# A trunk step on eight cores: tile work of ScalarE and VectorE skewed by a tile, keys turned eight to five products behind, norm products moved to tile 7 and past it

## The chip, the cores and the metric

The kernel runs on the eight cores of one Trainium2 chip. Each core runs the same program on its own rows and none waits for another. The metric is the device time of the slowest core in microseconds, the median of three runs.

## What is computed

One layer: an HGRN2 gated linear recurrence and a SwiGLU feed-forward, both behind an RMS norm and added to the stream, over 2048 prompt frames and 64 sample frames of 1024 features, in float32. Cut to what matters here:

```python
def _hgrn2(h, layer, state, w_in, lower_bounds, out_gain, w_out):
    q, f, i, g = jnp.split(h @ w_in, [nk, 2 * nk, 2 * nk + HG_HEADS * HG_DV], axis=-1)
    lb = jnp.cumsum(jax.nn.softmax(lower_bounds.astype(F32), axis=0), axis=0)[layer]
    fg = lb + (1.0 - lb) * jax.nn.sigmoid(f.astype(F32))
    k = 1.0 - fg
    logf = jnp.log(fg)
    o, state = _chunked_scan(_gla_chunk, state, (heads(q), heads(k), heads(i), heads(logf)), min(CHUNK, T))
    o = _rmsnorm(o.transpose(0, 2, 1, 3), out_gain).reshape(B, T, HG_HEADS * HG_DV)
    return (o * jax.nn.silu(g.astype(F32))).astype(h.dtype) @ w_out, state
...
h = _rmsnorm(x, norm_mix[layer])
x = x + mix
x = x + _swiglu(_rmsnorm(x, norm_ffn[layer]), ffn_w_gu[layer], ffn_w_down[layer])
```

## The kernel before

Each core owns 264 of the 2112 frames. To start its recurrence it needs the state that the frames before its own leave, so it works through up to 1792 preceding frames, in reversed order, in two passes; then it computes its own frames.

**First pass.** Seven blocks of 256 frames; a block has eight tiles of 128 gate features, so the tiles run from J = 0 to 55. For a tile TensorE makes a product of 24 matmuls (`forget`, by `three`, lines 357 to 360: eight slices of the frames x, each as high times high, high times low and low times high part). VectorE multiplies it by the norm (`normed`, line 1100: a "normed tile"), ScalarE takes the sigmoid in place (line 802), and VectorE scales it and runs the product scan (`decay`, lines 1106 and 1110). GpSimd subtracts neighbouring values of the scan (`decayed_keys`, lines 1488 and 1489: the keys), TensorE turns them by two transposes into one of two banks (`turn_keys`, line 399), and ScalarE keeps them, scaled by a turned column of the norm (`keep_keys_turned`, lines 810 and 817). Five banks hold products that are not normed yet, two hold turned keys, four buffers hold keys that are not turned.

**Beside it.** During a block the x of the next one is prepared: ScalarE splits off the high part (`x_high`, line 775), VectorE the low part (`x_low`, line 1088), two slices for a tile and engine in later blocks and four in block 0. ScalarE squares pairs of slices (`square_pair`, line 781), GpSimd adds the pairs and then the two halves (`add_pair`, lines 1470 and 1477), and TensorE sums over the features by a product with ones (`norm_sums`, line 376: the "norm product"). ScalarE turns that into the norm by a logarithm and an exponential, each with a load of its table (`norm`, lines 794 and 796). ScalarE and VectorE also split the eight weight pieces (lines 748 and 1067).

**Second pass.** From the turned keys and the frames (56 units of 12 matmuls, `key_sums`) the kernel builds the sum that the state comes from. The last five keys are turned and kept in its first units. Behind it come the core's own projections, scores, output and the feed-forward.

Every engine runs its own list in order, and semaphores order them. Where a step stands is set by written rules: `turned_after(J)` is the last key turned after product J, `turned_here(J)` the keys turned there, `NORM_AFTER` lists the products behind which the norm products stand, `NORM_SLOT` the tiles of ScalarE behind which it takes a norm, and `x_in_slot`, `pairs_in_slot` and `add_in_slot` say what of the next block stands in a tile.

Of the kernel before, what the change touches and what calls it, by code (L numbers as in the profile page):

```python
# [17 lines left out]
ALU = mybir.AluOpType  # L18
# [6 lines left out]
KT = D // P  # L25
# [11 lines left out]
NB = 256  # L37
TILES = NB // P
PRE = (NCORES - 1) * TB - DEC
BLOCKS = -(-PRE // NB)  # L40
# [30 lines left out]

def turned_after(J):

    return J - 6 if J < 16 else J - 5


NORM_AFTER = (2, 9, 15) + tuple(KT * b + 6 for b in range(2, BLOCKS - 1))
NORM_SLOT = (7, 15) + tuple(KT * b + 6 for b in range(2, BLOCKS - 1))
OWN_X_AT, PIECES_AT, OWN_NORM_AFTER = 2 * TOKENS + 2, 2 * TOKENS + 14, 2 * TOKENS + 9
OWN_LOADS = tuple(2 * TOKENS + AHEAD + 1 + 2 * r for r in range(RING))  # L80

# [1 line left out]
def x_in_slot(J):  # L83

    b, m = divmod(J, KT)
    if b == BLOCKS - 1:
        return ()
    if b == 0:
        return range(4 * (m - 2), 4 * (m - 1)) if m in (2, 3) else ()
    return range(2 * (m - 1), 2 * m) if 1 <= m <= 4 else ()  # L90


def pairs_in_slot(J):

    b, m = divmod(J, KT)
    if b == BLOCKS - 1:
        return ()
    if b == 0:
        return {3: (0,), 4: (1, 2), 5: (3,)}.get(m, ())
    return (m - 1,) if 1 <= m <= 4 else ()  # L100


def add_in_slot(J):

    b, m = divmod(J, KT)
    first = 4 if b == 0 else 2
    return m - first + 1 if b < BLOCKS - 1 and first <= m < first + KT // 2 - 1 else None


# [10 lines left out]
def hybrid_layer(nc, x_pre, x_own, x_tok, w_all, small, state_in, y_t, state_mid, state_end,  # L120
# [180 lines left out]
    def turned_here(J):  # L301

        return range(max(turned_after(J - 1) + 1, 0), turned_after(J) + 1)
# [49 lines left out]
    with nc.Block() as block:  # L353

        @block.tensor
        def _(pe):
# [13 lines left out]
            def norm_sums(b):  # L370

                pe.wait_ge(pair_added, KT // 2 * (b + 1))
                if b > 0:

                    pe.wait_ge(ln_done, b)
                pe.matmul(bank[NORM_BANK][:, 0:NB], ones[:], ssq_pre[:], start=True, stop=True).then_inc(norm_done, 1)  # L376

            def forget(b, m):
# [363 lines left out]
        def _(act):  # L742
            act_fn = nc.scalar.activation

            def forget_weights_high(i):

                act.wait_ge(w_staged[i % RING], 16 * (i // RING + 1))
                act_fn(wf_hi[:, i], w_stage[:, i % RING], ACT.Copy).then_inc(wf_hi_ready, 1)
# [55 lines left out]
            def keep_keys_turned(J):  # L804

                b, m = divmod(J, KT)
                if m == 0:
                    g = turn(b, -1)
                    act.wait_ge(t_done, g + 1)
                    act_fn(rstd_col[:, TILES * b:TILES * (b + 1)],  # L810
                           bank[T_BANK[g % 2]][:, 0:NB].rearrange("p (i n) -> p i n", i=TILES)[:, :, 0], ACT.Copy).then_inc(t_kept, 1)
                    act.wait_ge(t_kept, g + 1)
                g, half, at = turn(b, m), m // 4, m % 4 * P
                act.wait_ge(t_done, g + 1)
                for i in range(TILES):
                    t = TILES * b + i
                    op = act_fn(kraw[:, half, t, at:at + P], bank[T_BANK[g % 2]][:, i * P:(i + 1) * P], ACT.Copy, scale=rstd_col[:, t:t + 1])
                op.then_inc(t_kept, 1)
# [47 lines left out]
            forget_weights_high(5)  # L866
            norm(0)
            forget_weights_high(6)
            forget_weights_high(7)
            for J in range(KT * BLOCKS):  # L870
                b, m = divmod(J, KT)
                sigmoid(J)
                for k in x_in_slot(J):
                    x_high(b + 1, k)
                for p in pairs_in_slot(J):
                    square_pair(b + 1, p)
                for turned in turned_here(J):
                    keep_keys_turned(turned)
                if b == BLOCKS - 1 and 1 <= m < KT - 1:
                    keys_high(0, 2 * m - 2)  # L880
                    keys_high(0, 2 * m - 1)
                if b == BLOCKS - 1 and m >= KT - AHEAD:
                    frames_high(m - (KT - AHEAD))
                if J in NORM_SLOT:
                    norm(NORM_SLOT.index(J) + 1)
# [177 lines left out]
        def _(dve):  # L1063
            def forget_weights_low(i):

                dve.wait_ge(wf_hi_ready, i + 1)
                nc.vector.tensor_tensor(wf_lo[:, i], w_stage[:, i % RING], wf_hi[:, i].bitcast(F32), ALU.subtract).then_inc(wf_lo_ready, 1)
# [13 lines left out]
            def x_low(b, k):  # L1081

                dve.wait_ge(x_hi_ready, KT * b + k + 1)
                if b < BLOCKS:
                    hi, lo, src = x_pre_hi[:, b % 2, k], x_pre_lo[:, b % 2, k], x_raw[:, k * NB:(k + 1) * NB]
                else:
                    hi, lo, src = x_hi[:, k], x_lo[:, k], x_own_raw[:, k * TB:(k + 1) * TB]
                nc.vector.scalar_tensor_tensor(out=lo, in0=src, scalar=gmix[:, k:k + 1], in1=hi.bitcast(F32),  # L1088
                                               op0=ALU.mult, op1=ALU.subtract).then_inc(x_lo_ready, 1)

            def normed(b, m):

                J = KT * b + m
                dve.wait_ge(f_done, J + 1)
                if m == 0:
                    dve.wait_ge(rstd_ready, b + 1)

                if J >= 2:
                    dve.wait_ge(scan_ready, J - 1)
                nc.vector.tensor_tensor(fn[:, J % 2], bank[F_BANK[J % len(F_BANK)]][:, 0:NB], rstd_pre[:, b % 2], ALU.mult).then_inc(fn_ready, 1)  # L1100
# [49 lines left out]
            for J in range(KT * BLOCKS):  # L1150
                b, m = divmod(J, KT)
                normed(b, m)
                if J >= 1:
                    decay(J - 1)
                if J < 2:
                    forget_weights_low(KT - 2 + J)
                for k in x_in_slot(J):
                    x_low(b + 1, k)
                if b == BLOCKS - 1 and 1 <= m < KT - 1:
                    keys_low(0, 2 * m - 2)  # L1160
                    keys_low(0, 2 * m - 1)
                if b == BLOCKS - 1 and m >= KT - AHEAD:
                    frames_low(m - (KT - AHEAD))
# [290 lines left out]
        def _(pool):  # L1454
# [10 lines left out]
            def add_pair(b, p):  # L1465

                pool.wait_ge(pair_squared, KT // 2 * b + p + 1)
                if p > 1:
                    pool.wait_ge(pair_added, KT // 2 * b + p - 1)
                nc.gpsimd.tensor_tensor(xsq_pre[:, 0], xsq_pre[:, 0], xsq_pre[:, p], ALU.add).then_inc(pair_added, 1)  # L1470
                if p < KT // 2 - 1:
                    return
                pool.wait_ge(pair_added, KT // 2 * b + KT // 2 - 1)
                if b > 0:

                    pool.wait_ge(norm_done, b)
                nc.gpsimd.tensor_tensor(ssq_pre[:], xsq_pre[:, 0, 0:NB], xsq_pre[:, 0, NB:2 * NB], ALU.add).then_inc(pair_added, 1)  # L1477

            def decayed_keys(J):
# [217 lines left out]
```

## Time and profile before

| | |
|---|---|
| median of 3 runs | 729.52 us (728.58 to 738.94) |
| the profiled execution | 729.68 us, span 727.9 us |
| spans of the eight cores | 723.5 to 727.9 us |
| TensorE busy | 701.4 us, 96% |
| VectorE, ScalarE, GpSimd busy | 425.0, 378.8, 152.7 us |
| chain that ended last | TensorE 80%, VectorE 6%, GpSimd 4%, ScalarE 3%, DMA 3% |

The span is that of the slowest core, from its first to its last instruction. In the rows PE is TensorE, PEld its weight load, DVE VectorE, ACT ScalarE, POOL GpSimd. A matmul's end is modelled, so neighbouring matmuls overlap in the rows and a float32 matmul of one pass pair is shown as two records.

### The profile page before, as it was taken

To read this page: it belongs to the slowest core of one execution; us is meant where nothing else is said; L and a number is where in the kernel's file an instruction comes from. 1 tells how busy PE (TensorE), PEld (TensorE's weight loads), DVE (VectorE), ACT (ScalarE), POOL (GpSimd) and SP (SyncE) were. 2 spreads that over 40 slices of the span, in tenths; PEclk is the share of its full clock that TensorE was granted. 3 is DMA by queue.
4 is the path that set the end of the run, shared out by engine and by line. 5 is a ranking of instruction groups with operands and counts; after the bars stand their busy time and mean duration, and the time that the engine had idled before them with its cause. 6 is when DMAs were issued, how large, how long until landed. Compare 5 with 4: busy or idle time off the path is not lost.

```text
span 727.9 us, 12888 instructions; the slowest of 8 cores (723.5 to 727.9 us)
## 1 busy us (share of the span) xinstructions
PE 701.4 (96%) x5172; PEld 667.7 (92%) x5172; DVE 425.0 (58%) x671; ACT 378.8 (52%) x671; POOL 152.7 (21%) x261
## 2 busy tenths in 40 slices
PE   7978989989899999999999999999999999999998
PEld 7968989989898888788899999999999999999998
DVE  5759557467585244165237777735776656665442
ACT  6647755666555344275146453247668444444331
POOL 2448445354332000040000000000032222222000
PEclk9989999999999999999999999999999999999999
DMA  8314011030004322853425433532855655654661
GB/s 232 116 59 112 6 59 53 8 116 1 1 30 131 100 90 72 236 171 103 143 59 174 118 91 109 176 120 63 264 142 193 210 174 177 184 181 140 209 189 52
DMA packets 28284, 88.52 MB, mean 122 GB/s; under 512 B 3408, under 2 KB 4432, under 8 KB 27152
## 3 DMA queue, kind: packets, MB, share of 16 engines
q1 hardware_dynamic: 27648, 85.59, 38.3%
q0 software_dynamic: 576, 2.10, 0.9%
q8 instruction: 41, 0.67, 0.4%
q14 instruction: 19, 0.16, 0.1%
HBM read 85.28 MB, written 3.18 MB: 122 GB/s over the span
## 4 chain that ended last, share of the span: by engine, by line
PE 80%; DVE 6%; POOL 4%; ACT 3%; DMA 3%; issue 2%; SPq 0%; DVEq 0%; POOLq 0%; ACTq 0%
PE bank L358 23%; PE bank L359 23%; PE bank L360 23%; PE bank L512 4%; DVE cum L1110 2%; DMA xk_raw<-x_tok 2%; POOL xsq_pre L1470 2%; DVE fn L1106 2%; PE bank L497 1%; PE bank L399 1%; DMA x_raw<-x_pre 1%; POOL ssq_pre L1477 1%; PE bank L612 1%; PE bank L376 1%; PE bank L652 1%
## 5 line engine op out<-in xcount | busy, mean ns | idle before, releaser
L759 ACT ACTIVATE w_hi<-w_raw 128x1024 fp32r<-128x1024 f32 (+1 forms) x108 | 112.4, 1043 | 144.1 <-PE bank L360 106.2
L1073 DVE TENSOR_TENSOR w_lo<-w_raw,w_hi 128x1024 fp32r<-128x1024 f32 (+1 forms) x108 | 130.1, 1209 | 79.0 <-ACT w_hi L759 78.4
L358 PE MATMUL bank<-x_pre_hi,wf_hi 128*128 128x256 f32 x448 | 133.6, 298 | 2.7 <-DVE x_pre_lo L1088 1.6
L359 PE MATMUL bank<-x_pre_lo,wf_hi 128*128 128x256 f32 x448 | 128.8, 287 | 0.0
L360 PE MATMUL bank<-x_pre_hi,wf_lo 128*128 128x256 f32 x448 | 128.5, 287 | 0.0
L358 PE MATMUL bank<-h_hi,w_hi 128*128 128x264 f32 x352 | 100.6, 286 | 0.7 <-DVE w_lo L1073 0.7
L359 PE MATMUL bank<-h_lo,w_hi 128*128 128x264 f32 x352 | 99.7, 283 | 0.0
L360 PE MATMUL bank<-h_hi,w_lo 128*128 128x264 f32 x352 | 99.7, 283 | 0.0
L358 PEld LDWEIGHTS bank<-x_pre_hi,wf_hi 128*128 128x128 f32 x448 | 87.9, 196 | 3.1 <-issue 1.8
L358 PE MATMUL bank<-kt_hi,xk_hi 128*128 128x512 f32 x224 | 88.2, 394 | 0.8 <-DVE xk_lo L1121 0.8
L359 PEld LDWEIGHTS bank<-x_pre_lo,wf_hi 128*128 128x128 f32 x448 | 88.2, 197 | 0.0
L360 PEld LDWEIGHTS bank<-x_pre_hi,wf_lo 128*128 128x128 f32 x448 | 87.9, 196 | 0.0
L359 PE MATMUL bank<-kt_lo,xk_hi 128*128 128x512 f32 x224 | 87.3, 390 | 0.0
L360 PE MATMUL bank<-kt_hi,xk_lo 128*128 128x512 f32 x224 | 87.3, 390 | 0.0
L1121 DVE TENSOR_TENSOR xk_lo<-xk_raw,xk_hi 128x512 fp32r<-128x512 f32 x56 | 40.6, 731 | 78.0 <-ACT xk_hi L841 78.0
L841 ACT ACTIVATE xk_hi<-xk_raw 128x512 fp32r<-128x512 f32 x56 | 34.9, 629 | 70.6 <-PE bank L360 52.4
L358 PEld LDWEIGHTS bank<-h_hi,w_hi 128*128 128x128 f32 x352 | 66.3, 188 | 1.4 <-DVE w_lo L1073 0.9
L359 PEld LDWEIGHTS bank<-h_lo,w_hi 128*128 128x128 f32 x352 | 66.3, 188 | 0.0
L360 PEld LDWEIGHTS bank<-h_hi,w_lo 128*128 128x128 f32 x352 | 66.0, 188 | 0.0
L1100 DVE TENSOR_TENSOR fn<-bank,rstd_pre 128x256 f32<-128x256 f32 x56 | 23.6, 422 | 58.7 <-PE bank L360 43.9
L358 PE MATMUL bank<-x_hi,w_hi 128*128 128x264 f32 x192 | 55.1, 287 | 0.0
L359 PE MATMUL bank<-x_lo,w_hi 128*128 128x264 f32 x192 | 54.4, 283 | 0.0
(190 smaller groups left out, 1559.9 us busy)
## 6 DMA issues: line engine op xcount, KB each, us to landing
w_raw<-w_all SPq DMA_DIRECT2D x100, 512.0 KB, 3.7
xk_raw<-x_tok SPq DMA_DIRECT2D x56, 256.0 KB, 2.8
x_raw<-x_pre SPq DMA_DIRECT2D x6, 1024.0 KB, 6.4
w_stage<-w_all SPq DMA_DIRECT2D x8, 512.0 KB, 6.5
w_raw<-w_all SPq DMA_DIRECT2D x8, 384.0 KB, 3.2
x_own_raw<-x_own SPq DMA_DIRECT2D x1, 1056.0 KB, 6.9
x<-x_own SPq DMA_DIRECT2D x1, 1056.0 KB, 9.4
y_t<-y_out SPq DMA_DIRECT2D x8, 132.0 KB, 3.2
```

The costliest lines, as they stand in the source:

```text
L358: pe.matmul(out, sta_hi, mov_hi, start=start, stop=False, skip_group_check=loose)
L359: pe.matmul(out, sta_hi, mov_lo, start=False, stop=False, skip_group_check=loose)
L360: return pe.matmul(out, sta_lo, mov_hi, start=False, stop=stop, skip_group_check=loose)
L512: mm = pe.matmul(bank[G_BANK[m % 2]][:, 0:TB], lo if part == 2 else hi, x_lo[:, i] if part == 1 else x_hi[:, i], start=i == 0 and part == ...
L759: act_fn(w_hi[:, i % RING, 0:cols], w_raw[:, i % RING, 0:cols], ACT.Copy).then_inc(w_hi_ready, 1)
L841: act_fn(xk_hi[:, u % XK], xk_raw[:, u % XR], ACT.Copy).then_inc(xk_hi_ready, 1)
L1073: nc.vector.tensor_tensor(w_lo[:, i % RING, 0:cols], w_raw[:, i % RING, 0:cols], w_hi[:, i % RING, 0:cols].bitcast(F32), ALU.subtract).the ...
L1100: nc.vector.tensor_tensor(fn[:, J % 2], bank[F_BANK[J % len(F_BANK)]][:, 0:NB], rstd_pre[:, b % 2], ALU.mult).then_inc(fn_ready, 1)
L1106: nc.vector.tensor_scalar(fn[:, J % 2], fn[:, J % 2], oml[:, m:m + 1], lb[:, m:m + 1], ALU.mult, ALU.add).then_inc(f_ready, 1)
L1110: nc.vector.tensor_tensor_scan(cum[:, J % 2], fn[:, J % 2], zeros[:], carry[:, m:m + 1], ALU.mult, ALU.add).then_inc(scan_ready, 1)
L1121: nc.vector.tensor_tensor(xk_lo[:, u % XK], xk_raw[:, u % XR], xk_hi[:, u % XK].bitcast(F32), ALU.subtract).then_inc(xk_lo_ready, 1)
L1470: nc.gpsimd.tensor_tensor(xsq_pre[:, 0], xsq_pre[:, 0], xsq_pre[:, p], ALU.add).then_inc(pair_added, 1)
```

## The change

Four rules change, and with them the place of some instructions; one is added and one left out.
- Keys are turned eight products behind (before: six), then seven from tile 12, six from 18 and five from 24. ScalarE keeps them by a rule of its own, `kept_after`: from its tile 7 on it keeps what is turned up to three tiles further on in TensorE's order, later two, then one.
- Norm products 1 to 6 stand behind products 10, 16, 23, 31, 39 and 47 (before: 9, 15, 22, 30, 38, 46). GpSimd's additions stand a tile earlier (two in block 0). Norm product 0 is made as two products over the two halves of the added pairs, and the addition of the halves falls away in block 0.
- ScalarE splits x one tile ahead of VectorE's rule, and VectorE splits between the normed tile and the decay of the tile before; before, behind the decay.
- At the start the last weight pieces are split a little later.

```diff
--- before.py
+++ after.py
@@ -71,39 +71,44 @@
 
 def turned_after(J):
 
-    return J - 6 if J < 16 else J - 5
-
-
-NORM_AFTER = (2, 9, 15) + tuple(KT * b + 6 for b in range(2, BLOCKS - 1))
-NORM_SLOT = (7, 15) + tuple(KT * b + 6 for b in range(2, BLOCKS - 1))
+    return J - (8 if J < 12 else 7 if J < 18 else 6 if J < 24 else 5)
+
+
+def kept_after(J):
+
+    return min(J + (0 if J < 7 else 3 if J < 12 else 2 if J < 20 else 1), KT * BLOCKS - 1)
+
+
+NORM_AFTER = (2, 10, 16) + tuple(KT * b + 7 for b in range(2, BLOCKS - 1))
+NORM_SLOT = (7,) + tuple(KT * b + 7 for b in range(1, BLOCKS - 1))
 OWN_X_AT, PIECES_AT, OWN_NORM_AFTER = 2 * TOKENS + 2, 2 * TOKENS + 14, 2 * TOKENS + 9
 OWN_LOADS = tuple(2 * TOKENS + AHEAD + 1 + 2 * r for r in range(RING))
 
 
 def x_in_slot(J):
+
+    b, m = divmod(J, KT)
+    if not 0 <= b < BLOCKS - 1:
+        return ()
+    if b == 0:
+        return range(4 * (m - 2), 4 * (m - 1)) if m in (2, 3) else ()
+    return range(2 * (m - 1), 2 * m) if 1 <= m <= 4 else ()
+
+
+def pairs_in_slot(J):
 
     b, m = divmod(J, KT)
     if b == BLOCKS - 1:
         return ()
     if b == 0:
-        return range(4 * (m - 2), 4 * (m - 1)) if m in (2, 3) else ()
-    return range(2 * (m - 1), 2 * m) if 1 <= m <= 4 else ()
-
-
-def pairs_in_slot(J):
+        return {3: (0, 1), 4: (2, 3)}.get(m, ())
+    return (m - 1,) if 1 <= m <= 4 else ()
+
+
+def add_in_slot(J):
 
     b, m = divmod(J, KT)
-    if b == BLOCKS - 1:
-        return ()
-    if b == 0:
-        return {3: (0,), 4: (1, 2), 5: (3,)}.get(m, ())
-    return (m - 1,) if 1 <= m <= 4 else ()
-
-
-def add_in_slot(J):
-
-    b, m = divmod(J, KT)
-    first = 4 if b == 0 else 2
+    first = 2 if b == 0 else 1
     return m - first + 1 if b < BLOCKS - 1 and first <= m < first + KT // 2 - 1 else None
 
 
@@ -373,6 +378,10 @@
                 if b > 0:
 
                     pe.wait_ge(ln_done, b)
+                if b == 0:
+                    pe.matmul(bank[NORM_BANK][:, 0:NB], ones[:], xsq_pre[:, 0, 0:NB], start=True, stop=False)
+                    pe.matmul(bank[NORM_BANK][:, 0:NB], ones[:], xsq_pre[:, 0, NB:2 * NB], start=False, stop=True).then_inc(norm_done, 1)
+                    return
                 pe.matmul(bank[NORM_BANK][:, 0:NB], ones[:], ssq_pre[:], start=True, stop=True).then_inc(norm_done, 1)
 
             def forget(b, m):
@@ -866,16 +875,18 @@
             forget_weights_high(5)
             norm(0)
             forget_weights_high(6)
-            forget_weights_high(7)
             for J in range(KT * BLOCKS):
                 b, m = divmod(J, KT)
                 sigmoid(J)
-                for k in x_in_slot(J):
+                if J == 0:
+                    forget_weights_high(7)
+                for k in x_in_slot(J + 1):
                     x_high(b + 1, k)
                 for p in pairs_in_slot(J):
                     square_pair(b + 1, p)
-                for turned in turned_here(J):
-                    keep_keys_turned(turned)
+                for upto in range(kept_after(J - 1) + 1, kept_after(J) + 1):
+                    for turned in turned_here(upto):
+                        keep_keys_turned(turned)
                 if b == BLOCKS - 1 and 1 <= m < KT - 1:
                     keys_high(0, 2 * m - 2)
                     keys_high(0, 2 * m - 1)
@@ -1150,12 +1161,12 @@
             for J in range(KT * BLOCKS):
                 b, m = divmod(J, KT)
                 normed(b, m)
+                if 1 <= J < 3:
+                    forget_weights_low(KT - 3 + J)
+                for k in x_in_slot(J):
+                    x_low(b + 1, k)
                 if J >= 1:
                     decay(J - 1)
-                if J < 2:
-                    forget_weights_low(KT - 2 + J)
-                for k in x_in_slot(J):
-                    x_low(b + 1, k)
                 if b == BLOCKS - 1 and 1 <= m < KT - 1:
                     keys_low(0, 2 * m - 2)
                     keys_low(0, 2 * m - 1)
@@ -1467,13 +1478,12 @@
                 pool.wait_ge(pair_squared, KT // 2 * b + p + 1)
                 if p > 1:
                     pool.wait_ge(pair_added, KT // 2 * b + p - 1)
-                nc.gpsimd.tensor_tensor(xsq_pre[:, 0], xsq_pre[:, 0], xsq_pre[:, p], ALU.add).then_inc(pair_added, 1)
-                if p < KT // 2 - 1:
+                whole = b == 0 and p == KT // 2 - 1
+                nc.gpsimd.tensor_tensor(xsq_pre[:, 0], xsq_pre[:, 0], xsq_pre[:, p], ALU.add).then_inc(pair_added, 2 if whole else 1)
+                if whole or p < KT // 2 - 1:
                     return
                 pool.wait_ge(pair_added, KT // 2 * b + KT // 2 - 1)
-                if b > 0:
-
-                    pool.wait_ge(norm_done, b)
+                pool.wait_ge(norm_done, b)
                 nc.gpsimd.tensor_tensor(ssq_pre[:], xsq_pre[:, 0, 0:NB], xsq_pre[:, 0, NB:2 * NB], ALU.add).then_inc(pair_added, 1)
 
             def decayed_keys(J):
```

ScalarE, tiles 3 to 7 and the norm behind them, before. `fn` is the sigmoid in place, `xsq_pre` a square, `kraw` a kept key, `rstd_pre` the norm.

```order
24 L802 ACTIVATE fn<-fn 128x256
25 L781 ACTIVATE xsq_pre<-x_raw 128x512 x2
26 L802 ACTIVATE fn<-fn 128x256
27 L781 ACTIVATE xsq_pre<-x_raw 128x512
28 L802 ACTIVATE fn<-fn 128x256
29 L810 ACTIVATE rstd_col<-bank 128x2
30 L817 ACTIVATE kraw<-bank,rstd_col 128x128 x2
31 L802 ACTIVATE fn<-fn 128x256
32 L817 ACTIVATE kraw<-bank,rstd_col 128x128 x2
33 L794 ACT_TABLE_LOAD
34 L794 ACTIVATE rstd_pre<-bank,eps 128x256
```

The same place of ScalarE in the changed kernel, from tile 3 on.

```order
25 L811 ACTIVATE fn<-fn 128x256
26 L790 ACTIVATE xsq_pre<-x_raw 128x512 x2
27 L811 ACTIVATE fn<-fn 128x256
28 L790 ACTIVATE xsq_pre<-x_raw 128x512 x2
29 L811 ACTIVATE fn<-fn 128x256 x3
30 L819 ACTIVATE rstd_col<-bank 128x2
31 L826 ACTIVATE kraw<-bank,rstd_col 128x128 x6
32 L803 ACT_TABLE_LOAD
33 L803 ACTIVATE rstd_pre<-bank,eps 128x256
```

The column of the norm is now kept behind sigmoid 7, the last of the three in a row, and keys 0, 1 and 2 right behind it.

GpSimd from the key of tile 3 on, before. `k_dec` is a key, `xsq_pre` an addition of pairs, `ssq_pre` that of the halves.

```order
27 L1488 TENSOR_TENSOR k_dec<-carry,cum 128x1
28 L1489 TENSOR_TENSOR k_dec<-cum 128x255
29 L1491 COPY carry<-cum 128x1
30 L1488 TENSOR_TENSOR k_dec<-carry,cum 128x1
31 L1489 TENSOR_TENSOR k_dec<-cum 128x255
32 L1491 COPY carry<-cum 128x1
33 L1470 TENSOR_TENSOR xsq_pre<-xsq_pre 128x512
```

The changed kernel, from the key of tile 2 on.

```order
23 L1498 TENSOR_TENSOR k_dec<-carry,cum 128x1
24 L1499 TENSOR_TENSOR k_dec<-cum 128x255
25 L1501 COPY carry<-cum 128x1
26 L1482 TENSOR_TENSOR xsq_pre<-xsq_pre 128x512
27 L1498 TENSOR_TENSOR k_dec<-carry,cum 128x1
28 L1499 TENSOR_TENSOR k_dec<-cum 128x255
29 L1501 COPY carry<-cum 128x1
30 L1482 TENSOR_TENSOR xsq_pre<-xsq_pre 128x512
```

The first addition follows the key of tile 2, where it followed that of tile 4.

## Rows read from the trace of the kernel before

**Rows 1.** Cores: span and mean granted clock of TensorE.
```profile
core 0: 727.9 us, clock 0.991
```

**Rows 2.** Stretches, core 0: length, then each engine's busy time, granted clock, DMA share, GB/s.
```profile
420.00:728.00 308.00, 304.38 (x2561) 301.38 (x2560) 184.43 (x276) 146.36 (x209) 38.84 (x33) 1.00 0.51 158
```

**Rows 3.** Who waited for whom, TensorE, 0 to 245 us: total, times, longest.
```profile
PE bank L376 <- POOL ssq_pre L1477: 11.4, 7, 2.2
PE bank L399 <- ACT rstd_col L810: 4.9, 1, 4.9
PE bank L399 <- ACT kraw L817: 1.9, 2, 1.5
```

**Rows 4.** Timeline of TensorE: start, length, instruction, idle time before it and releaser.
```profile
21.80 0.70 PE L376 MATMUL bank<-ssq_pre,ones 128*128 128x256 f32 x2 [1.29 <-POOL ssq_pre L1477]
...
42.23 0.66 PE L399 MATMUL bank<-ident,k_dec 128*128 128x128 f32 x2 [4.92 <-ACT rstd_col L810]
...
99.01 1.22 PE L376 MATMUL bank<-ssq_pre,ones 128*128 128x256 f32 x2 [2.21 <-POOL ssq_pre L1477]
...
128.33 0.70 PE L376 MATMUL bank<-ssq_pre,ones 128*128 128x256 f32 x2 [2.21 <-POOL ssq_pre L1477]
```

**Rows 5.** Timeline of TensorE: product 7's first matmul, and two turned keys a tile apart.
```profile
34.19 0.36 PE L358 MATMUL bank<-x_pre_hi,wf_hi 128*128 128x256 f32 x1
...
107.19 0.38 PE L399 MATMUL bank<-ident,k_dec 128*128 128x128 f32 x2
...
110.28 0.38 PE L399 MATMUL bank<-ident,k_dec 128*128 128x128 f32 x2
```

**Rows 6.** Costliest groups of the page: busy, mean ns of one, idle before.
```profile
L359 PE MATMUL bank<-x_pre_lo,wf_hi 128*128 128x256 f32 x448 | 128.8, 287 | 0.0
```

**Rows 7.** Stretches of core 0 as in rows 2: the granted clock is third from last.
```profile
42.00:51.00 9.00, 8.73 (x52) 8.56 (x52) 4.48 (x5) 2.92 (x8) 6.16 (x11) 0.69 0.28 112
...
99.00:104.00 5.00, 4.99 (x28) 4.70 (x29) 0.51 (x1) 3.26 (x5) 0.88 (x3) 0.68 0.00 0
...
128.00:134.00 6.00, 5.67 (x33) 5.58 (x34) 1.17 (x3) 4.64 (x7) 1.15 (x4) 0.72 0.01 4
...
157.00:163.00 6.00, 5.29 (x43) 5.20 (x44) 2.60 (x5) 4.26 (x7) 1.53 (x4) 1.00 0.53 190
```

**Rows 8.** Timeline of ScalarE at the norm of block 2.
```profile
75.05 1.28 ACT L794 ACT_TABLE_LOAD   x1
...
78.13 0.42 ACT L796 ACTIVATE rstd_pre<-rstd_pre 128x256 f32<-128x256 f32 x1
78.56 1.28 ACT L802 ACT_TABLE_LOAD   x1
```

**Rows 9.** Timeline of VectorE: normed tiles 5 to 7, a scan, two splits of x.
```profile
39.52 0.42 DVE L1100 TENSOR_TENSOR fn<-bank,rstd_pre 128x256 f32<-128x256 f32 x1 [0.52 <-DVE cum L1110]
...
41.15 0.42 DVE L1100 TENSOR_TENSOR fn<-bank,rstd_pre 128x256 f32<-128x256 f32 x1
...
42.06 1.78 DVE L1110 TENSOR_TENSOR_SCAN cum<-fn,carry,zeros 128x256 f32<-128x256 f32 x1
43.95 0.42 DVE L1100 TENSOR_TENSOR fn<-bank,rstd_pre 128x256 f32<-128x256 f32 x1
...
85.69 0.86 DVE L1088 SCALAR_TENSOR_TENSOR x_pre_lo<-x_raw,consts,x_pre_hi 128x256 fp32r<-128x256 f32 x2
```

**Rows 10.** Timeline of GpSimd: additions, first and last DMA issue, a key's subtraction.
```profile
20.16 1.58 POOL L1477 TENSOR_TENSOR ssq_pre<-xsq_pre 128x256 f32<-128x256 f32 x1
...
42.03 1.27 POOL L1470 TENSOR_TENSOR xsq_pre<-xsq_pre 128x512 f32<-128x512 f32 x1
...
56.75 0.72 POOL L1516 DMA_DIRECT2D ret_out<-ret_in  x1
...
60.66 0.54 POOL L1519 DMA_DIRECT2D conv_zero<-zeros  x1
...
86.16 0.86 POOL L1489 TENSOR_TENSOR k_dec<-cum 128x255 f32<-128x255 f32 x1
```

## The prediction

> **What bounds the kernel now.** I read the cores first [rows 1]: the slowest of the eight spans 727.9 us. Then TensorE by stretch: in the last 308 us it is busy 304.38 us at full granted clock [rows 2], so that stretch can only shift. The rest is the first pass, tiles 0 to 55, ending at about 214 us. There the list of who waited for whom [rows 3] holds three groups on TensorE: 11.4 us over 7 norm products that wait for GpSimd's sums of squares, 4.9 us once for the first column of a turned norm, 1.9 us over two waits for kept keys. The timeline places them [rows 4]: norm product 0 at 21.80, turned key 1 at 42.23 after 4.92 us, and from 99.01 on a wait of 2.21 us in each block of eight tiles (four alike; 99.01 and 128.33 stand for them, 29.3 us apart). An undisturbed tile costs 3.09 us, from 107.19 to 110.28 [rows 5], so its 24 products start 0.13 us apart while each is shown 0.287 us long [rows 6]: a wait costs about 0.16 us more than shown, 1.6 us over ten. Last the granted clock [rows 7]: 0.69 of full over 9 us behind the 4.92 us wait, 0.68 over 5 and 0.72 over 6 us behind two of the 2.21 us waits, 1.00 behind a third. Half of full is the low level (1.2 against 2.4 GHz); one minus the mean clock, times the stretch, is 2.8 + 1.6 + 1.7 = 6.1 us.
>
> So at stake are 18.2 + 1.6 + 6.1 = 25.9 us, all in the first pass.
>
> **Part 1, norm product 0 from the two half sums.** The wait of 1.29 us [rows 4] goes, because the 1.58 us addition behind the pairs [rows 10] is no longer waited for; a second product comes, half of a 0.70 us row, 0.35 us. The norm of block 0 is ready some 1.2 us earlier.
>
> **Part 2, norm products a tile later and pair additions a tile earlier.** GpSimd's last sum for the next block moves from its tile 4 to its tile 3, TensorE's product from tile 6 to 7: two tiles, 6.2 us, against a wait of 2.21. In blocks 2 to 5 I cost what remains at 0.2 us together. What takes part of the margin: ScalarE now turns to a norm only after it has kept the keys turned one TensorE tile further on, 3.09 us later, and from there the norm takes 3.5 us from the table load at 75.05 to the end of the exponential at 78.55 [rows 8]. VectorE's first tile of a block then starts some 5.3 us behind TensorE. That is hidden while it is under four tiles, since five banks hold unnormed tiles (12.4 us).
>
> **Part 3, keys turned eight behind.** Key 1 now comes after product 9 instead of 7. It needs the norm's turned column kept, and ScalarE keeps it only in its tile 7, behind sigmoid 7, which needs VectorE's normed tile 7. Before, it stood in tile 6. So the question is when normed tile 7 is there. Before: 43.95 [rows 9]. The norm is 1.2 us earlier, and the first sigmoid no longer stands behind a second weight split of 1.0 us. Against that, all three pair additions now fall ahead of normed tile 7, where one did. What one costs is in rows 9: normed tiles start 1.63 us apart (39.52 to 41.15) without, 2.80 us (41.15 to 43.95) with one, since the scan at 42.06 takes 1.78 us, ending half a microsecond behind GpSimd's addition (42.03, 1.27 us) [rows 10]. Two more are +2.3 us. With 0.5 us for the latencies that the split of x used to cover (order: norm, split, decay), it comes to 43.95 - 1.2 - 1.0 + 2.3 + 0.5 = 44.5. The turn follows 1.08 us behind it, as 42.23 followed 41.15: 45.6. TensorE by then: product 7 started at 34.19 [rows 5]; less 1.1 for norm product 0 and 0.34 for the turns after product 6, which leave, it starts at 32.75; two products and two pairs of turns on, product 9 starts at 38.9 and ends at 41.9. **Wait at tile 9: about 3.5 us as the profile shows it.** Bounds: about 1 us, if the additions meet nothing (normed tile 7 then stands at 42.2), and the 4.9 us of before. I take 3.5, nearest the observed collisions. It is long enough that I let the clock fall behind it as it did at 42, 2.7 us (bounds 0 and 2.8).
>
> The Trainium skill speaks to this (SBUF - State Buffer, Who interferes with whom): VectorE instructions with two SBUF inputs and GpSimd instructions that read SBUF take turns at one port pair, and whichever comes second fully blocks. The scan at 42.06 behaves so. By that rule the splits of x (two SBUF inputs) would be blocked too, and the time would be that of rival B, not of the sum.
>
> **Part 4, two keys in one tile.** Keys 4 and 5 stand together after product 12, 11 and 12 after 18, 18 and 19 after 24. Two banks hold turned keys, so key 5 needs key 3 kept. Key 3 is kept behind the norm, a sigmoid with its table load of 1.28 [rows 8], two splits and its own turn: 3.5 + 1.3 + 0.4 + 0.9 + 0.6 = 6.7 us after key 2, itself turned after product 10; and key 2 itself is kept 0.6 us behind its turn, 7.3 in all; TensorE is back after two tiles of 3.09: wait **1.2 us**. Tile 19 repeats it for key 13 behind norm 2: **1.1 us**. At tile 24 key 17 has long been kept: 0.
>
> **Part 5, norm product 2 after tile 16.** Its sums stand behind GpSimd's eight DMA issues, from 56.75 to past 60.66 [rows 10], 4.5 us, then keys 8 to 11 and three additions. These now start only after scan 7, which waits for norm 1. Eight, nine, ten, eleven at 1.3 us, additions and sum 4.6, collisions 2 and the 0.9 us splits among the scans put the sum some 17.5 us behind normed tile 8, TensorE's tile 16 ends 15.8 us behind it: wait **1.6 us** (bounds 0 and 3). Before, it was one of the seven that sum to 11.4.
>
> **Costed at nothing.** The order of VectorE's split and decay in later blocks: decay is needed for a key five tiles on. ScalarE's splits of x a tile early: the x of the next block is issued some four tiles before ScalarE's first split of it, and in rows 3 TensorE waits for no x. GpSimd's wait for norm_done with b = 0 is passed by tile 4. The second pass: the same keys are turned and kept at its start; TensorE is busy there throughout, and ScalarE's last splits come about one tile later against a lead of four frame tiles. If that cover is gone, the most it costs is one tile, 3.1 us.
>
> **The sum.** Removed 25.9. Added: product 0.35; waits 3.5 + 1.2 + 1.6 + 1.1 + 0.2 = 7.6, their unseen part 0.8; clock 2.7; together 11.5. Gain 14.4. The profiled execution took 729.68 us (span 727.9), the median of three is 729.52, so I take the same time for both: **715.3 us**, 2.0% less.
>
> **Rivals.**
> A: the start is not held. GpSimd and VectorE slip past each other at tiles 2 to 4, or normed tile 7 is there when product 9 ends. Then 2.5 of the 3.5 us of wait and the 2.7 of clock are not paid: 710. For it: normed tile 5 at 39.52 followed a pause of 0.52 us that need not come again, and VectorE has no wait but its own chain. Against it: both additions in rows 9 and 10 met a scan.
> B: the norm waits survive. Before, a split of x never ran under a pair addition; now the split follows the normed tile, just where GpSimd adds. Two splits take 0.86 us beside a key's 0.86 us subtraction (85.69 and 86.16) [rows 9, 10], little more than alone. Held for a whole addition they cost up to 1.3 us in three tiles of each block; sums come 1 to 2 us later, and some 1.4 us of wait stand again in each of four blocks: 715.3 + 5.6 = 721. The skill's rule above gives this case.
> C: nothing. TensorE's lead is given back where the passes meet, because ScalarE and VectorE finish tile 55 and the first frames no sooner: 729. Against: behind it both have air, VectorE 184.43 and ScalarE 146.36 us of 308 [rows 2].
> D, slower: VectorE becomes the bound of the pass. Its own work for a block is eight tiles at 1.63, eight splits at 0.43 and three collisions at 1.17: 20.0 us. The norm's round (product, one more tile 3.1, key 0.6, norm 3.5, sigmoid 1.7, 0.6 to start) is 9.5; if the two lie end to end and not overlapped, a block takes 29.5 us, what it takes now (29.3). It decides once locks add over 2.3 us to a block; at 3 us more, six blocks cost 19 and the start gives 4 back: 744. Against: the banks let TensorE run on meanwhile.
>
> **How the numbers follow.** Forecast 0.51, A 0.22, B 0.19, C 0.05, D 0.03. The forecast's own spread is 711 to 719. The range takes in A with 2 us to spare and half of B: 708 to 721; beyond it lie half of B, C and D. Two per cent, about what a measurement of this kernel can tell from no change, is 14.6 us, a time of 714.9; my forecast lies on it. Faster by more: A and some four tenths of the forecast, 0.43. Within: 0.54. Slower: 0.03.
>
> **What would show it.** Step 1: no wait at norm product 0. Step 2: none over 0.5 us at norm products 3 to 6, full clock from 100 us on. Step 3: TensorE idle 3 to 4 us before turned key 1 at about 45.6, low clock behind it; if product 10 starts before 43, A holds. Step 4: waits near 1 us at tiles 12 and 19. Step 5: 1.6 us before norm product 2. Pass one ends near 200 us. The prediction is wrong if normed tile 7 is far from 44.5, or if a wait over 2 us stands in a later block.

## The result, and the profile after

The changed kernel takes **721.81 us** (median of 8 runs, 721.03 to 726.07) against 729.99 us for the kernel before on the same chip. The ratio is 0.989, 95% interval 0.986 to 0.9921: a gain of 8.2 us where 14.4 were forecast. The time lies 0.8 us above the range.

The profiled execution took 721.91 us. Its slowest core is now core 4, and its granted clock is the same as that of the slowest core before [rows 1]; the quickest core stands beside it here:

```profile
core 4: 720.2 us, clock 0.991
...
core 6: 715.2 us, clock 0.998
```

The last 308 us are as before, 304.38 us of TensorE in [rows 2] and 304.85 now, so the change is ahead of them:

```profile
412.00:720.00 308.00, 304.85 (x2568) 302.05 (x2566) 185.13 (x276) 146.37 (x209) 38.85 (x33) 1.00 0.52 158
```

The matmul itself is as it was, in the group that answers to [rows 6]:

```profile
L364 PE MATMUL bank<-x_pre_lo,wf_hi 128*128 128x256 f32 x448 | 128.9, 288 | 0.0
```

Who waited for whom on TensorE from 0 to 245 us, core 4, in the columns of [rows 3]:

```profile
PE bank L385 <- POOL ssq_pre L1487: 4.6, 3, 2.8
PE bank L363 <- DVE x_pre_lo L1099: 3.7, 1, 3.7
PE bank L408 <- ACT rstd_col L819: 3.5, 1, 3.5
PE bank L408 <- ACT kraw L826: 2.4, 2, 1.2
```

The norm products wait three times instead of seven, 4.6 us for 11.4; the turned column costs 3.5 for 4.9, the kept keys 2.4 for 1.9. Together 10.5 for 18.2. The first product's wait for x varies from core to core in both kernels (before, 1.6 us on core 0 and 3.4 on core 4).

The timeline of TensorE places them. These rows answer to [rows 4]:

```profile
46.75 0.66 PE L408 MATMUL bank<-ident,k_dec 128*128 128x128 f32 x2 [3.52 <-ACT rstd_col L819]
...
60.70 0.41 PE L408 MATMUL bank<-ident,k_dec 128*128 128x128 f32 x2 [1.17 <-ACT kraw L826]
...
76.24 0.90 PE L385 MATMUL bank<-ssq_pre,ones 128*128 128x256 f32 x2 [2.78 <-POOL ssq_pre L1487]
...
103.41 0.70 PE L385 MATMUL bank<-ssq_pre,ones 128*128 128x256 f32 x2 [1.49 <-POOL ssq_pre L1487]
...
129.59 0.70 PE L385 MATMUL bank<-ssq_pre,ones 128*128 128x256 f32 x2 [0.30 <-POOL ssq_pre L1487]
...
155.24 0.70 PE L385 MATMUL bank<-ssq_pre,ones 128*128 128x256 f32 x2
```

A wait of 1.19 us at tile 19 stands between the third and the fourth. From norm product 2 on each block loses less than the one before it. Before, norm product 2 waited 1.03 us, less than now, and each of the four behind it 2.21 us.

The granted clock, answering to [rows 7] (core 4, TensorE alone; the clock is third from last):

```profile
10.00:20.00 10.00, 8.63 (x59) 0.83 0.89 293
...
46.00:60.00 14.00, 12.78 (x82) 0.76 0.01 2
...
76.00:84.00 8.00, 7.76 (x50) 0.79 0.01 4
```

One minus the clock, times the stretch, is 1.7 + 3.4 + 1.7 = 6.8 us. Before it was 6.1 on the slowest core. The low level moved to behind other waits and did not become shorter. The first of the three cost nothing: products 0 and 1 take 7.37 us on this core (11.37 to 18.74) and 7.36 us on core 0 before (10.10 to 17.46), at full clock there but with a wait of 1.07 us for a weight piece between them. So 5.1 us count.

VectorE around normed tile 7, and then where splits of x and scalings meet GpSimd's additions, answering to [rows 9]:

```profile
45.67 0.42 DVE L1111 TENSOR_TENSOR fn<-bank,rstd_pre 128x256 f32<-128x256 f32 x1
...
65.00 3.17 DVE L1099 SCALAR_TENSOR_TENSOR x_pre_lo<-x_raw,consts,x_pre_hi 128x256 fp32r<-128x256 f32 x2
...
90.31 0.42 DVE L1111 TENSOR_TENSOR fn<-bank,rstd_pre 128x256 f32<-128x256 f32 x1
90.65 1.07 DVE L1099 SCALAR_TENSOR_TENSOR x_pre_lo<-x_raw,consts,x_pre_hi 128x256 fp32r<-128x256 f32 x2
91.64 0.40 DVE L1117 TENSOR_SCALAR fn<-fn,oml,lb 128x256 f32<-128x256 f32 x1
...
92.93 0.42 DVE L1111 TENSOR_TENSOR fn<-bank,rstd_pre 128x256 f32<-128x256 f32 x1
...
94.27 1.39 DVE L1117 TENSOR_SCALAR fn<-fn,oml,lb 128x256 f32<-128x256 f32 x1
...
97.87 1.37 DVE L1117 TENSOR_SCALAR fn<-fn,oml,lb 128x256 f32<-128x256 f32 x1
```

GpSimd at the same places, answering to [rows 10]:

```profile
64.68 0.61 POOL L1499 TENSOR_TENSOR k_dec<-cum 128x255 f32<-128x255 f32 x1
...
65.53 0.60 POOL L1499 TENSOR_TENSOR k_dec<-cum 128x255 f32<-128x255 f32 x1
...
66.22 1.27 POOL L1482 TENSOR_TENSOR xsq_pre<-xsq_pre 128x512 f32<-128x512 f32 x1
...
90.43 0.61 POOL L1499 TENSOR_TENSOR k_dec<-cum 128x255 f32<-128x255 f32 x1
...
93.94 1.55 POOL L1482 TENSOR_TENSOR xsq_pre<-xsq_pre 128x512 f32<-128x512 f32 x1
...
97.55 1.54 POOL L1482 TENSOR_TENSOR xsq_pre<-xsq_pre 128x512 f32<-128x512 f32 x1
...
102.37 0.99 POOL L1487 TENSOR_TENSOR ssq_pre<-xsq_pre 128x256 f32<-128x256 f32 x1
```

Read the two together. With GpSimd idle the scaling (line 1117) takes 0.40 us, as at 91.64; at 94.27 and 97.87, under the additions from 93.94 and 97.55, it takes 1.39 and 1.37. The pair of splits at 65.00 takes 3.17 us where 0.86 was the row before [rows 9]: behind its eight DMA issues GpSimd runs two keys and an addition without a pause, from 64.53 to 67.49.

Last, ScalarE at norm 2, answering to [rows 8]:

```profile
81.82 0.63 ACT L826 ACTIVATE kraw<-bank,rstd_col 128x128 f32<-128x128 f32 x2 [3.29 <-PE bank L408]
82.47 1.28 ACT L803 ACT_TABLE_LOAD   x1
...
85.55 0.42 ACT L805 ACTIVATE rstd_pre<-rstd_pre 128x256 f32<-128x256 f32 x1
```

The norm product stands at 76.24. ScalarE, free and idle, first waits 3.29 us for keys that TensorE turns only behind the next product, keeps them, and only then takes the norm.

### The profile page after: what moved, and what is told of

It reads as the page before. It is cut to its first block, busy times and chain, and to the rows that moved or that the text cites. A ratio compares the mean times of both kernels' runs of the same rounds, so it can differ in the third digit from the quotient of the medians.

```text
span 720.2 us, 12891 instructions; the slowest of 8 cores (715.2 to 720.2 us)
## 1 busy us (share of the span) xinstructions
PE 700.7 (97%) x5174; PEld 667.2 (93%) x5174; DVE 435.1 (60%) x671; ACT 378.8 (53%) x671; POOL 151.8 (21%) x260
## 4 chain that ended last, share of the span: by engine, by line
PE 80%; DVE 9%; ACT 4%; DMA 3%; issue 2%; POOL 1%; SPq 1%; DVEq 0%; ACTq 0%; POOLq 0%
PE bank L363 23%; PE bank L364 23%; PE bank L365 23%; PE bank L521 4%; PE bank L506 2%; DVE cum L1121 2%; DVE fn L1117 2%; DVE x_pre_lo L1099 2%; DMA xk_raw<-x_tok 2%; DMA x_raw<-x_pre 1%; PE bank L408 1%; ACT kraw L826 1%; DVE kt_lo L1126 1%; DVE fn L1111 1%; PE bank L621 1%
## 5 line engine op out<-in xcount | busy, mean ns | idle before, releaser
L365 PE MATMUL bank<-x_hi,w_lo 128*128 128x264 f32 x192 | 54.4, 283 | 0.0
```

The source lines that it names most:

```text
L365: return pe.matmul(out, sta_lo, mov_hi, start=False, stop=stop, skip_group_check=loose)
```

## The experiments

Eight kernels were run, each timed in three rounds beside the kernel before, which stood at 729.92 us in the first four and at 729.43 in the others. A gain over the changed kernel is the difference of the medians, from 721.81 us, which was measured beside a median of 729.99 us for the kernel before; the three medians of that one differ by up to 0.6 us, so a difference of that size shows nothing. All but the fifth are the changed kernel with the edit shown.

**1. GpSimd's additions a tile later**, where they stood before, the rest of the change left in.

```diff
-    first = 2 if b == 0 else 1
+    first = 3 if b == 0 else 2
```

> The changed kernel with GpSimd's pair additions one tile later again (from tile 3 in block 0, from tile 2 in later blocks). The changed kernel takes 721.8 us. Theory 'collisions at the start' (each pair addition ahead of normed tile 7 costs VectorE about 1.2 us): two instead of three stand ahead of it, so TensorE's wait before turned key 1 falls from 3.5 to about 2.3 us. Theory 'sums have no air' (the norm products of blocks 2 and 3 wait because the sums come late): their waits grow by a good tile's work of GpSimd, 2.8 to about 5 us and 1.5 to about 4, and one of 1 to 2 us comes back in blocks 4 to 6; in all about 728. Rival 'the sums have air': waits as they are, about 720.5.

Measured: 732.13 us, ratio 1.0032 (1.0019 to 1.0044): 10.3 us slower than the changed kernel, slower than the kernel before too. The waits on the slowest core:

```profile
PE bank L385 <- POOL ssq_pre L1487: 13.2, 5, 4.2
...
PE bank L408 <- ACT rstd_col L819: 2.5, 1, 2.5
```

The norm waits grow by 8.6 us and the wait for the column shrinks by 1.0, because only two additions now fall ahead of normed tile 7. The slowest core's clock is 0.986. So the rest of the change gains nothing without the earlier additions: it is 2.2 us slower than the kernel before in the same runs. I had expected 728, so I had set their price too low.

**2. VectorE splits x behind the decay**, as before.

```diff
-                for k in x_in_slot(J):
-                    x_low(b + 1, k)
                 if J >= 1:
                     decay(J - 1)
+                for k in x_in_slot(J):
+                    x_low(b + 1, k)
```

> The changed kernel with VectorE's split of x behind the decay again, as in the kernel before; nothing else. Theory 'the skew puts the splits under GpSimd's additions' (two splits took 3.17 us at 65.00 in the changed kernel, 0.86 in the kernel before): no pair of splits takes over 1.2 us, the sums of blocks 2 and 3 come 1 to 2 us earlier, the norm waits fall from 2.8 to about 1.5 and from 1.5 to about 0.5, in all 719.3. Rival 'GpSimd's addition meets whatever VectorE does then': the same time is lost on scans and decays, 721.8 within 0.7.

Measured: 717.16 us, ratio 0.9829 (0.9812 to 0.9846), 4.6 us better. No norm product from number 3 on shows a wait, though number 3 still starts only 0.05 us behind the end of its sum (100.05 for 100.00):

```profile
PE bank L408 <- ACT rstd_col L819: 3.1, 1, 3.1
...
PE bank L385 <- POOL ssq_pre L1487: 1.8, 1, 1.8
```

Where it comes from, the timeline of VectorE in this kernel says, at the tiles shown above of after:

```profile
88.19 0.42 DVE L1111 TENSOR_TENSOR fn<-bank,rstd_pre 128x256 f32<-128x256 f32 x1
...
88.96 0.75 DVE L1121 TENSOR_TENSOR_SCAN cum<-fn,carry,zeros 128x256 f32<-128x256 f32 x1
89.63 0.85 DVE L1099 SCALAR_TENSOR_TENSOR x_pre_lo<-x_raw,consts,x_pre_hi 128x256 fp32r<-128x256 f32 x2
90.40 0.41 DVE L1111 TENSOR_TENSOR fn<-bank,rstd_pre 128x256 f32<-128x256 f32 x1
...
94.39 1.81 DVE L1121 TENSOR_TENSOR_SCAN cum<-fn,carry,zeros 128x256 f32<-128x256 f32 x1
```

And GpSimd's key beside the splits of 89.63:

```profile
90.09 0.86 POOL L1499 TENSOR_TENSOR k_dec<-cum 128x255 f32<-128x255 f32 x1
```

Tiles start 2.21 us apart, where after has 2.62 (90.31 to 92.93), with the same four kinds of instruction. The additions still hold VectorE, now its scan (1.81 at 94.39) and once a pair of splits (1.85 at 91.84). So their holding did not go away. The 0.41 us have two parts. In after GpSimd's subtraction starts first (90.43, 0.61 us), and the splits behind it, at 90.65, take 1.07 us; here the splits start first (0.85 us), and the subtraction takes 0.86. That is 0.22 us for VectorE. The other 0.2 us stand behind the scan: the next normed tile starts 0.10 us after its end (90.21 and 90.31 in after), the splits start 0.08 us ahead of it (89.63 for 89.71). In the four tiles with splits the order is worth 0.26 to 0.41 us. From the end of norm 2 to the end of the sum for norm 3 after takes 17.4 us (85.97 to 103.36), this kernel 15.9 (84.11 to 100.00).

**3. GpSimd's eight DMA issues moved from tile 7 to the end of the pass.**

```diff
-                if J == KT - 1:
+                if J == KT * BLOCKS - 1:
```

> The changed kernel with GpSimd's eight DMA issues (4.3 us on its queue behind key 7) moved behind key 55, the last. Theory 'the issues make the sums of block 2 late': the wait before norm product 2 falls from 2.8 to about 1 us, the run of GpSimd's work that held VectorE's splits for 3.17 us is gone, 719.8. Rival 'VectorE sets the pace there' (norm 1 comes late and GpSimd waits for scans): 2.8 stays within 0.5, 721.8.

Measured: 717.73 us, ratio 0.9841 (0.9823 to 0.9859), 4.1 us better. Norm product 2 waits 1.50 us instead of 2.78, norm product 3 still 1.50. The first is worth 1.3 us. The low clock behind it is gone too: it is 1.00 from 72 to 86 us, where after loses 1.7. The product 0 of this core starts at 10.83 for 11.37, 0.5 us earlier; for the last 0.6 us I have no row.

**4. ScalarE takes a norm ahead of the keys that it keeps in that tile.**

```diff
+                if J in NORM_SLOT and J > 7:
+                    norm(NORM_SLOT.index(J) + 1)
                 for upto in range(kept_after(J - 1) + 1, kept_after(J) + 1):
+                    if J == 7 and upto == 10:
+                        norm(1)
                     for turned in turned_here(upto):
                         keep_keys_turned(turned)
...
-                if J in NORM_SLOT:
-                    norm(NORM_SLOT.index(J) + 1)
```

> The changed kernel with ScalarE's norms ahead of the keys that are turned a tile later: in tile 7 it keeps what is turned up to product 9, then takes the norm, then keeps the rest; in tiles 15, 23, 31, 39 and 47 the norm stands right behind the sigmoid. Theory 'the norm's round is the bound of the blocks' (ScalarE waited 3.29 us for a key turned after product 17 before it took norm 2, and VectorE 6.65 us for that norm): norm 2 is there about 5 us earlier, the wait of 1.2 us at tile 19 and that of 1.5 us before norm product 3 go, norm product 4 too; 718.5. Rival 'the sums are late for their own reasons': 721.8 within 0.7.

Measured: 714.46 us, ratio 0.9787 (0.9768 to 0.9807), 7.4 us better, more than twice what I gave it. The waits:

```profile
PE bank L408 <- ACT rstd_col L819: 3.5, 1, 3.5
PE bank L385 <- POOL ssq_pre L1489: 2.2, 1, 2.2
```

The waits for kept keys at tiles 12 and 19, the one at norm product 3 and that at 4 are all gone: 4.8 us with what norm product 2 no longer waits. The low clock behind the wait at tile 9 costs 1.8 us for 3.5 (0.92 from 40 to 62 us, where after has 0.84), which makes 6.5 of the 7.4. ScalarE in this kernel, at norm 2:

```profile
76.03 1.28 ACT L803 ACT_TABLE_LOAD   x1
...
79.11 0.42 ACT L805 ACTIVATE rstd_pre<-rstd_pre 128x256 f32<-128x256 f32 x1
```

The keys follow at 79.43. The norm product stands at 73.73, the norm is done at 79.53, 5.8 us behind it; in after it took 9.7 (76.24 to 85.97).

**5. The norm part alone**, put into the kernel before: the later norm products, the earlier additions with ScalarE's squares ahead of them, and the halves of norm 0, with keys turned six behind and no skew. Its core (the two-product form of norm 0 is that of the change):

```diff
-NORM_AFTER = (2, 9, 15) + tuple(KT * b + 6 for b in range(2, BLOCKS - 1))
-NORM_SLOT = (7, 15) + tuple(KT * b + 6 for b in range(2, BLOCKS - 1))
+NORM_AFTER = (2, 10, 16) + tuple(KT * b + 7 for b in range(2, BLOCKS - 1))
+NORM_SLOT = (7,) + tuple(KT * b + 7 for b in range(1, BLOCKS - 1))
...
-    first = 4 if b == 0 else 2
+    first = 2 if b == 0 else 1
```

> The kernel before with only the norm part of the change: norm products a tile later, pair additions a tile earlier (two in block 0), ScalarE's squares with them, norm product 0 over the two halves; keys still six and five products behind, no skew of ScalarE or VectorE. The kernel before takes 729.9 us, the changed one 721.8. Theory 'the gain is the norm part's, and the skew gives some of it back': the four waits of 2.21 us go, the first of 1.29 too, the wait before turned key 1 stays near 5 us (a second pair addition now meets VectorE ahead of it), no pair of splits is held; 719, faster than the full change. Rival 'the norm part needs the skew': waits of 1 us and more before norm products 3 to 6 stay, 724 or more.

Measured: 722.16 us, ratio 0.990 (0.9879 to 0.9921): as much as the whole change, though 3 us more than I had expected of it: the wait for the column, which I had put near 5 us, is 7.7. No norm product waits at all. The waits for keys in their place:

```profile
PE bank L403 <- ACT rstd_col L814: 7.7, 1, 7.7
PE bank L403 <- ACT kraw L821: 6.0, 2, 4.6
```

That is 13.6 us of waits for keys against 5.9 in after, and after has 4.6 us of norm waits that this kernel has not. So what this kernel lacks, the longer lag and the orders that came with it, took 7.7 us of waits for keys away and gave 4.6 of norm waits back. That the norm waits come from the orders is shown by experiments 2 and 4, where most of them go; that the other waits went by the lag is not shown, as no run changes the lag by itself. From product 0's start to the last norm product after is 2.9 us quicker (169.5 for 172.4); it then waits 0.8 us for a frame split of VectorE where the passes meet, which this kernel does not, and its slowest core started 1.0 us later. For the last 1.1 us I have no row. In the medians all that is left is 0.35 us, too little to tell from none.

This kernel also shows what a norm product costs that truly waits for nothing. Here stand its last two, then the last one of after, then GpSimd's sum that this one follows:

```profile
157.39 0.59 PE L380 MATMUL bank<-ssq_pre,ones 128*128 128x256 f32 x2
...
182.77 0.59 PE L380 MATMUL bank<-ssq_pre,ones 128*128 128x256 f32 x2
```

```profile
180.91 0.70 PE L385 MATMUL bank<-ssq_pre,ones 128*128 128x256 f32 x2
```

```profile
179.85 1.00 POOL L1487 TENSOR_TENSOR ssq_pre<-xsq_pre 128x256 f32<-128x256 f32 x1
```

A block takes 25.38 us here (157.39 to 182.77) and 25.67 in after (155.24 to 180.91), though no wait is shown in either. After's norm product starts 0.06 us behind the end of the sum (180.85): it did wait, and the modelled end of the matmul ahead of it covers the 0.29 us. Before, a block took 27.87 us (157.71 to 185.58), 2.49 more than 25.38, with 2.21 shown. So a wait at a norm product costs 0.28 us more than its row says.

**6. ScalarE keeps ahead from tile 5**, not from tile 7.

```diff
-    return min(J + (0 if J < 7 else 3 if J < 12 else 2 if J < 20 else 1), KT * BLOCKS - 1)
+    return min(J + (0 if J < 5 else 3 if J < 12 else 2 if J < 20 else 1), KT * BLOCKS - 1)
```

> The changed kernel with ScalarE's keeping of keys three tiles ahead from its tile 5 on instead of 7: it keeps the norm's column behind sigmoid 5, not behind sigmoid 7. Theory 'turned key 1 waits for ScalarE's place in its list alone': VectorE's normed tile 5 stands at about 40.2 us, so the column is kept before product 9 ends; the wait of 3.5 us goes, the low clock behind it too, and little comes back, since the sum for norm product 1 is there at 46.1 us when TensorE would then be there; 717.5. Rival 'the wait moves': norm product 1 waits 2 us or more for its sum, or the wait at tile 12 grows by as much; 720.5.

Measured: 715.79 us, ratio 0.981 (0.9789 to 0.9832), 6.0 us better.

```profile
PE bank L385 <- POOL ssq_pre L1487: 4.6, 3, 2.8
```

Its granted clock behind norm product 2 (69.36):

```profile
60.00:100.00 40.00, 34.53 (x262) 0.91 0.17 54
```

The wait for the column (3.5 us) is gone while normed tile 7 stands where it stood (45.03 on this core). The wait was made by the place of one instruction in ScalarE's list. Of the other 2.5 us the clock gives about 1.5: it is 1.00 from 46 to 60 us, where after loses 3.4 us at 0.76, but it now loses 3.6 us behind norm product 2, where after loses 1.7. The product 0 of this core starts 0.9 us earlier (10.47 for 11.37).

**7 and 8. Experiments 2, 4 and 6 together, then 3 as well.**

> Three of the edits together: VectorE's split behind the decay, ScalarE's norms ahead of the keys turned a tile later, keeping from tile 5. Alone the first two took 4.6 and 7.3 us off the changed kernel. If the causes are apart, the sum (4.6 + 7.3 + 4.3) gives 705.6; I expect 708, since the first two both shorten the wait before norm product 3. No wait over 1 us in the later blocks.

> The three edits, and GpSimd's eight DMA issues behind key 55 as well. What is left before norm product 2 (about 1.5 us) goes too; 706.5. If the issues only mattered because VectorE's splits met the run of GpSimd's work behind them, it is the same as the three edits alone, 708.

Measured: 706.25 us, ratio 0.9678 (0.9656 to 0.9701), and with the DMA issues moved too 704.52 us, ratio 0.966 (0.9639 to 0.9681). The second beats both kernels, by 24.9 us the one before in the same runs and by 17.3 the changed one. Its first and last row in the list of TensorE's waits (between them 1.2 us for the constants of the start and 1.1 for weights), and its slowest core:

```profile
PE bank L363 <- DVE x_pre_lo L1101: 3.1, 1, 3.1
...
PE bank L408 <- ACT kraw L826: 0.2, 1, 0.2
```

```profile
core 3: 702.6 us, clock 1.000
```

What was at stake, 25.9 us by the prediction's count, is there but for 1.0 once nearly all the waits are gone. The gains do not add up: the three edits bring 4.6, 7.4 and 6.0 us one by one, 18.0, and 15.6 together, for they shorten some of the same waits. Moving the DMA issues is worth 1.7 us here and 4.1 by itself.

## Why the prediction missed

The direction held, and so did most of the chain that it was built on; the gain was 8.2 us and not 14.4. Three terms failed: the waits of the later norm products (Part 2, with an order "costed at nothing"), that of norm product 2 (Part 5), and the clock that comes back behind it. By its steps:

**Part 1, norm product 0:** held. No wait is shown there, for 1.29 before.

**Part 3, the wait at tile 9:** 3.52 us for "about 3.5", before key 1, turned at 46.75 for 45.6. Normed tile 7 came at 45.67 for 44.5, on a core whose product 0 starts 1.3 us later than on the core I had worked from, which moves TensorE and VectorE alike. All three additions met a scan or a scaling, as costed. The reading of why ScalarE is late was short: experiment 6 shows that the wait hung on the tile in which ScalarE keeps the column.

**Part 4, two keys in one tile:** 1.17 and 1.19 us for 1.2 and 1.1. Held, with the chain behind it: with the norm taken ahead of the keys (experiment 4) both go. (The sum as written, 7.3 less two tiles of 3.09, gives 1.1 for the first.)

**Part 5, norm product 2:** failed in size. 2.78 us for 1.6, +1.2. It waited 1.03 before, so here the change made a wait longer. The sum ends 18.6 us behind normed tile 8 (57.60 to 76.19) where I had 17.5. The DMA issues cost 1.3 of the wait (experiment 3); I had counted them, but not the 3.17 us that two splits are held behind them (1.07 without them, at 64.10 in experiment 3), for which I had "collisions 2" in all.

**Part 2, the later norm products:** failed in size. 1.49 + 0.30 us for "0.2 us together", +1.6. The two tiles of margin, 6.2 us, were used up by two things that I had written down and priced too low. ScalarE keeps the next tile's keys first, which I took as 3.09 us; norm 2 finished 9.7 us behind its product for 5.8 without that (experiment 4), 3.9 us. And "costed at nothing: the order of VectorE's split and decay" was wrong: it costs up to 0.41 us in a tile, 1.5 us from norm to sum, and 4.6 us of the whole (experiment 2). Redone with these two, 6.2 less 2.21 less 3.9 less 1.5 leaves a wait of 1.4 us at norm product 3, which showed 1.49.

**Rivals B and D:** what was lost stands in rival B's place, but at a third of its price, 1.8 us of waits where it set 5.6. That its 721 lies near the measured time is luck: the rest came from Part 5, the clock and the start. Of B's mechanism the rows show the holding itself: 3.17 us for two splits, 1.39 for a scaling. The Trainium skill (SBUF - State Buffer, Who interferes with whom) says that VectorE's instructions with two SBUF inputs contend with GpSimd's reads, that its tensor_scalar can contend too, and that whoever issues first gets the shared ports while the other fully blocks. With the additions the trace agrees (the scaling at 94.27 ends 0.17 us behind the addition); with a key's 0.61 us subtraction it shows less (two splits 1.07 for 0.85). Here lay a misreading of the prediction: the subtraction of 0.86 us beside which it saw two splits take 0.86 was itself the one held, as it takes 0.61 us when it comes first (experiment 2). But the order cost time in tiles without any addition too, and the scan is held in the split's place once the order is turned back, so holding by the additions alone, rival B's mechanism, does not explain the loss. Rival D had the shape of block 2: the norm's round and VectorE's tiles lie end to end, 9.7 and 17.4 us of the 27.2 from norm product 2 to norm product 3. But the next sum needs five of VectorE's tiles and not eight, so the block took less than D's 29.5, and the kernel was not slowed to 744.

**The clock:** failed. I let 6.1 us go and 2.7 come back, a gain of 3.4; 5.1 came back. The stretch behind the wait at tile 9 was foreseen (3.4 for 2.7), but norm product 2's wait, 2.78 us where I had 1.6, brought 1.7 more. The way of counting, one minus the clock times the stretch, also takes in some idle time: by the starts of TensorE's rows the low clock lengthened its work by 5.4 us before and by 4.1 after, of which 2.6 behind tile 9.

**The unseen part of a wait:** 0.28 us at a norm product (experiment 5) for 0.16. Ten waits before and eight after, the two that are not shown among them, make 0.6 us of gain, where I had 1.6 less 0.8.

**The core:** I worked on core 0 throughout. The slowest core is now core 4, whose product 0 starts at 11.37 us for 10.10 on core 0 before. Which core is the slowest changes from run to run, so this term is luck either way.

The ledger closes by spans, core 0 before against core 4 after. From product 0 to product 48 it was 179.24 us (10.10 to 189.34) and is 170.21 (11.37 to 181.58): 9.0 us, made of waits 7.7, unseen 0.6, clock 1.0, less 0.35 for the second product of norm 0. The later start takes 1.3 back, and 7.7 us are left, as the spans have it. Forecast were 14.4: the misses are 2.9 in the waits, 2.4 in the clock, 0.2 in the unseen part and 1.3 in the start, 6.8 together with rounding. The range failed because it held only half of rival B, and gave the clock one value where [rows 7] show a low and a full one behind equal waits.

## What to carry to other kernels

When a consumer is moved away from a producer, count what each engine does in between in its own order: a step that an idle engine may not take because another one stands ahead of it (the norm behind the keys, the column behind sigmoid 7) costs as much as work. Four edits to such lists, none with an instruction more or less, were worth 17.3 us, twice the change itself. And an order that "only" swaps two independent steps on a loaded engine must be priced by the distance of two tiles in the trace, not by whether a deadline is met.

## What the runs showed of the hardware

- A 128x256 scaling with one tensor in SBUF takes 0.40 us, and 1.39 under GpSimd's 128x512 addition. Beside a key's subtraction it matters who starts first: two splits take 0.85 us and the subtraction 0.86 when the splits do, 1.07 and 0.61 when the subtraction does. When GpSimd ran key, key and addition back to back, two splits took 3.17 us. In these rows a collision cost the more, the longer GpSimd ran without a pause.
- Behind the same wait the clock falls on some cores and not on others. Behind 3.5 us at 46 us it fell on seven of eight (0.76 to 0.88 from 46 to 60 us), behind 2.8 us at 76 on six (0.79 to 0.90 from 76 to 84); core 6 kept 1.00 in both and is the quickest (715.2 us). Since the slowest of eight counts, the time follows the unlucky core: on cores 4 and 6 product 0 starts at 11.37 and 11.38 us and the waits behind it agree within 0.1 us, yet their spans differ by 5.0 us.
- A wait at a norm product that costs TensorE under 0.3 us leaves no mark in the waits, as the row shows 0.28 us less than it costs. It shows in the period of a block, 25.67 for 25.38 us.
